# Order of the first twelve convolution steps in a two-layer hybrid trunk on eight cores

## What was changed

The twelve steps of chunks 0 to 3 are taken in another order: all three segments of chunks 0 and 1, then all three of chunks 2 and 3. Before, segments 0 and 1 of all four chunks came ahead of segment 2 of any. ScalarE's computing of h for segment 2 in the very first part is also placed 2 us earlier in its program order. The slots of the weights, their order in the stream and all later steps stay.

```diff
 def mix_steps(l, run):
-    steps = [("A", c, s) for c, s in ((0, 0), (1, 0), (0, 1), (1, 1), (2, 0), (2, 1), (3, 0), (3, 1), (0, 2), (1, 2), (2, 2), (3, 2))]
+    steps = [("A", c, s) for c, s in ((0, 0), (1, 0), (0, 1), (1, 1), (0, 2), (1, 2), (2, 0), (3, 0), (2, 1), (3, 1), (2, 2), (3, 2))]
...
             def h0_later(s):
                 for c in range(8):
-                    yield T("zb", 0, 0, 1, 0) + (4.0 if s == 2 else 20.0) + 0.5 * c
+                    yield T("zb", 0, 0, 1, 0) + (2.0 if s == 2 else 20.0) + 0.5 * c
                     h0(s, c)
```

## What the kernel has to compute

```python
for l in range(DEPTH):                                  # 2 layers
    h = x * (1.0 + sc1) + sh1
    z = h @ w_in[l] + b_in[l]                           # zb, zc, zx, zu, zv, zp, zg
    y_a = (zb * causal_dwconv(zc * zx, conv_a[l])) @ w_a_out[l]
    y_b = spatial_gating(gelu(zu), gelu(zv), ...) @ w_b_out[l]
    y_c = multiscale_pool(zp, w_pool[l], pool_scale[l])
    merged = g_a * y_a + g_b * y_b + g_c * y_c
    x = layer_norm(ALPHA * x + gt1 * (merged @ w_o[l]), ln1_g[l], ln1_b[l])
    h = x * (1.0 + sc2) + sh2
    up_a, up_g = split(h @ w_up[l] + b_up[l])
    f = gelu(causal_dwconv(up_a, conv_ffn[l]) + conv_ffn_b[l]) * up_g
    x = layer_norm(ALPHA * x + gt2 * (f @ w_down[l]), ln2_g[l], ln2_b[l])
```

## Where the time went without the edit

| what | value |
|---|---|
| time, median of 3 runs | 2472.89 us |
| profiled execution: its time, its span on the slowest core | 2473.5 us, 2472.0 us |
| TensorE matmul busy | 2378.3 us (96%) |
| VectorE busy | 1837.0 us (74%) |
| ScalarE busy | 1326.5 us (54%) |
| chain that ended last, TensorE share | 70% |
| granted TensorE clock on that core | 0.995 |
| TensorE waiting on streamed weights, whole span | 9.3 us in 6 waits, longest 4.9 us |

### One profiled run, no edit

The page is one execution under the profiler, slowest core; times in us unless marked ns, Lnnn a source line. Parts: engine busy times, 40 slices in busy tenths (PEclk is TensorE's granted clock), DMA queues, the critical chain, the costliest instruction groups (busy, mean ns, idle before and its releaser), DMA issues.

```text
span 2472.0 us, 49498 instructions; the slowest of 8 cores (2459.0 to 2472.0 us)
## 1 busy us (share of the span) xinstructions
PE 2378.3 (96%) x15872; PEld 1535.5 (62%) x15872; DVE 1837.0 (74%) x3644; ACT 1326.5 (54%) x2465; POOL 195.8 (8%) x365
## 2 busy tenths in 40 slices
PE   1999999999999999999999999999999999999997
PEld 0656666666666666666665666666666566666665
DVE  4678768986778887987678855897666885588756
ACT  4434546895433555897443333588633333458844
POOL 0110000000001000010001000000000100100000
PEclk9999999999999999999999999999999999999999
DMA  9737764583426773475393735245415174544411
GB/s 262 119 73 158 169 158 73 125 193 72 78 52 131 169 179 78 86 143 111 89 186 78 143 62 102 50 76 100 69 18 103 34 133 74 97 72 88 73 26 70
DMA packets 79437, 257.65 MB, mean 104 GB/s; under 512 B 9040, under 2 KB 21328, under 8 KB 79184
## 3 DMA queue, kind: packets, MB, share of 16 engines
q0 software_dynamic: 46944, 170.41, 40.9%
q1 hardware_dynamic: 32240, 84.07, 10.5%
HBM read 416.39 MB, written 8.46 MB: 172 GB/s over the span
## 4 chain that ended last, share of the span: by engine, by line
PE 70%; DVE 11%; issue 7%; ACT 6%; DMA 3%; SPq 1%; DVEq 1%; POOL 0%; ACTq 0%; POOLq 0%
PE PS L481 70%; DVE segs L932 5%; ACT segs L707 3%; DVE big L932 1%; DMA wsl<-wstream 1%; SPq L1425 1%; ACT L707 1%; DMA xT<-xs 1%; DVE rows L929 1%; DVE stat L1038 1%; ACT rows L707 1%; DVE lns L929 1%; DMA rows<-wada 1%; DVEq L274 1%; DVE xT L932 1%
## 5 line engine op out<-in xcount | busy, mean ns | idle before, releaser
L481 PE MATMUL PS<-hT,wsl 128*128 128x362 bf16 (+9 forms) x9312 | 1467.3, 312 | 65.2 <-ACT hT L707 49.6
L481 PEld LDWEIGHTS PS<-hT,wsl 128*128 128x128 bf16 x9312 | 903.3, 98 | 540.8 <-issue 79.4
L481 PE MATMUL PS<-big,wsl 128*128 128x298 bf16 (+6 forms) x3264 | 521.2, 311 | 0.0
L481 PEld LDWEIGHTS PS<-big,wsl 128*128 128x128 bf16 x3264 | 319.2, 98 | 164.1 <-issue 1.3
L932 DVE SCALAR_TENSOR_TENSOR segs<-segs,vecs_s 128x362 f32<-128x362 f32 (+5 forms) x528 | 305.5, 579 | 37.3 <-ACT segs L707 4.1
L707 ACT ACTIVATE segs<-PS,vecs_s 128x364 f32<-128x364 f32 (+14 forms) x456 | 247.0, 542 | 136.6 <-PE PS L481 115.4
L932 DVE SCALAR_TENSOR_TENSOR big<-PS,vecs_s,segs 128x362 bf16<-128x362 f32 (+13 forms) x444 | 253.8, 578 | 87.4 <-PE PS L481 66.5
L707 ACT ACTIVATE segs<-segs,vecs_s 128x298 f32<-128x298 f32 (+5 forms) x528 | 295.4, 579 | 39.4 <-DVE segs L932 16.6
L707 ACT ACTIVATE segs<-PS,hb 128x362 f32<-128x362 f32 (+6 forms) x288 | 156.1, 549 | 286.9 <-PE PS L481 253.4
L1367 POOL DMA_DIRECT2D wsl<-wstream x278 | 150.7, 545 | 1741.3 <-PE PS L481 1651.9
L932 DVE SCALAR_TENSOR_TENSOR segs<-segs,PS 128x362 f32<-128x362 f32 (+6 forms) x288 | 147.8, 515 | 147.5 <-PE PS L481 109.7
(11 more groups left out here) (93 smaller groups left out, 1664.4 us busy)
## 6 DMA issues: line engine op xcount, KB each, us to landing
wsl<-wstream POOLq DMA_DIRECT2D x278, 512.0 KB, 7.7
rows<-wada SPq DMA_DIRECT2D x83, 512.0 KB, 5.9
rows<-wstream POOLq DMA_DIRECT2D x46, 512.0 KB, 7.1
big<-wada SPq DMA_DIRECT2D x13, 512.0 KB, 21.6
rows<-xs SPq DMA_DIRECT2D x8, 576.0 KB, 3.6
rows<-wpool SPq DMA_DIRECT2D x8, 512.0 KB, 13.6
xT<-xs SPq DMA_DIRECT2D x2, 1448.0 KB, 32.7
rows<-bv SPq DMA_DIRECT2D x4, 512.0 KB, 7.3
```

What stands on the lines that cost most here:

```text
L481: return p.e.matmul(out, lhsT, rhs, start=start, stop=stop)
```

## A guess before measuring

The prediction took TensorE to bound this stretch, without a gap from its first matmul to the first V step. New waits of +3.3 and +3.6 us less 2.7 us of weight waits gave +4.2 us: 2476.8 us, range 2471.5 to 2481.

## On the chip

Run time stayed within half a per cent, up by 0.28%.

The changed kernel takes 2478.71 us (median of 12 runs) against 2472.49 us for the kernel before in the same comparison. The ratio is 1.0028, with a 95% interval of 1.0018 to 1.0037: slower by about 6.9 us. The forecast was 2476.8 us.

A forecast was written before the change was run, and what follows sets the result against it.

The forecast's parts named there:

- Waits for h: Start of layer 1: TensorE newly waits for h of segment 2, about 3.3 us, then 3.6 us the second time.
- The arrival of TensorE: First start of layer 1: TensorE reaches segment 2 at about 677.4 us and its eighth matmul a microsecond later.
- The gain: Chunk 4's weight waits of 1.61, 0.27 and 0.78 us should go, 2.7 us in all; slot 15's waits stay.
- The start: At the very start of the kernel, h of segment 2 was expected in time, or a microsecond late.
- Nothing is given back later: After the changed steps, TensorE's own chain has no slack to give back the +4.2 us.
- No change within 0.2%: Outcome class for the whole kernel's time, given chance 0.55; the forecast of 2476.8 us was called near its edge.
- The prediction's own way to 2480 us: Loading x for segment 2 or VectorE's normalisation backlog holds TensorE 1 to 2 us longer at each of three places: slower.

The follow-up runs named there:

- run 1: Not a follow-up experiment: the later pass through layers 0 and 1 within one kernel execution; its layer 1 section took 39.2 us before the change, 45.4 us after.

## Afterwards

### Why the prediction was nearly right, and what was mis-sized

In this part a number for a stretch of TensorE's timeline is a mean over the eight cores of the profiled execution, cut at the starts of the same matmuls before and after, unless a core is named.

**The main cause.** Where layer 1 begins, h of segment 2 comes out of the normalisation about 20 us after TensorE has begun the new part. The new order wants it after four conv steps, at 15 us; the old order wanted it after eight, at 30 us. TensorE waits, and behind the wait its granted clock falls from 1.00 to 0.50 (2.4 to 1.2 GHz) in one window of 5 us. The twelve steps grew by 5.7 us in run 0 and by 6.2 us in run 1, 11.9 us together. With the new order in layer 0 alone both were back at their old times (38.1 and 39.2 us) and the kernel took 2467.8 us, ratio 0.9982 to the kernel before; with it in layer 1 alone they were 43.6 and 45.3 us.

**Waits for h: the mechanism right, the size a little low.** The prediction gave 3.3 and 3.6 us of new waiting. On every core of the changed kernel the eighth matmul of segment 2 begins 4.1 and 4.0 us later than the unhindered order would have it. With the wait filled by extra matmuls, so that the clock stayed up, the steps were longer than before by the same 4.1 and 4.0 us. The arrival of TensorE was put 0.7 us too late in run 0: the forecast added up the 4.02 us that the timeline shows for one step, but the next matmul starts 3.86 us after the step does. Starts have to be subtracted, not lengths added. In run 1 it was 0.3 us too late, and the difference of the two times used there, 1882.4 and 1878.9 us, is 3.5 and not 3.6 us.

**The term that was missing: the clock.** The prediction priced a wait at its own length. Filling both waits with 48 matmuls that compute nothing needed brought the kernel from a ratio of 1.0028 to 1.0007 and cut the two sets of twelve steps by 1.6 and 2.2 us. That is the clock's share, 3.8 us. It isn't certain on each core: in the changed kernel core 2 had the same waits in run 1 and kept 1.00, and its steps took 43.4 us where those of the seven others took 45.5 to 46.0 us. The Trainium skill (TensorE: Matmul & The Clock Gate, HAM oscillation) describes a kernel whose waits for data, some 3 to 5 us each, bring its clock down again and again. Here the clock came down behind shorter waits, none above 2.06 us, at both starts of layer 1.

**The gain: right place, wrong size.** The prediction took off three waits for weights of conv chunk 4, 1.61, 0.27 and 0.78 us, 2.7 us in all as core 6 had them, and said that the wait for the last conv chunk's weights, which take the place of V weights, would stay. In the first mixing part the stretch from the first V step to the end of the V and conv steps shrank by 5.0 us, from 79.9 to 74.9 us. It held three things. The waits at chunk 4 went, 1.4 us. The wait for the last chunk's weights shrank from 3.7 to 1.9 us. And the clock no longer fell behind it on any core: the 64 matmuls there took 10.63 to 12.02 us on six cores before and 9.32 us on all after, 1.4 us less in the mean. The wait shrank because its load starts earlier. GpSimd issues that load right behind a small operation for V block 7 that itself waits for VectorE; on core 6 the operation started 12.2 us after TensorE's V step of block 7 before, and 10.2 us after it in the changed kernel. So VectorE lagged less. The missing waits at chunk 4 are not the reason: cores 3 and 7 had next to none before, and their operation started 12.3 and 12.6 us after the step, no sooner than on the others. What in the new order lets VectorE keep up stays open.

**The start.** The prediction expected h of segment 2 in time or a microsecond late there. The twelve steps took 0.9 us more in the mean, but on core 5, where VectorE waited for segment 1 of x until 59.45 us, they took 51.9 us against 47.0 us before: its waits for h added up to 2.3 us, and the two windows from 70 to 80 us had a granted clock of 0.85 and 0.81. With ScalarE's h put back by 2 us the mean cost grew by a further 2.4 us.

**Nothing is given back later: wrong by about 1.7 us.** The forecast said that TensorE's chain has no slack later on. In layer 1 run 0, before the change, TensorE waited 1.7 us for VectorE on every core soon after the V and conv steps. With the new order in layer 1 this wait is gone on every core. That fits a TensorE that arrives some 6 us later, but it wasn't tested by itself.

**The sum.** Predicted +3.3 + 3.6 - 2.7 = +4.2 us; measured by stretches +5.7 + 6.2 + 0.9 - 5.0 = +7.8 us, and about 6.9 us in the time. Added to the 2472.89 us that stood before it, +4.2 us gives 2477.1 us and not quite the 2476.8 us of the forecast. The direction and the places held, and the time, 2478.7 us, lies in the range (2471.5 to 2481 us). That it lies so near is in part luck: the clock, priced at nothing, added 3.8 us, and a gain 2.3 us larger than forecast and the 1.7 us given back took about as much off again. "No change within 0.2%" was given 0.55 and "slower" 0.38. The time came out 0.28% slower, with an interval of 0.18 to 0.37%, so by that line it lies between the two and nearer to slower. The prediction's own way to 2480 us, x or VectorE holding TensorE 1 to 2 us longer at each of the three places, came true in small part: the waits for h were 0.8 and 0.4 us longer than forecast, and on core 5 the start was late by x.

### What to carry to other kernels

Before moving work up in TensorE's order, compare when its input is ready with when TensorE will get there, both as distances from the start of the same stretch; a weight place that comes free earlier is worth little if the operand isn't there. Here a new wait of some 4 us on a busy TensorE cost its length and, in the mean, half as much again for the clock; a weight wait that shrank by 1.9 us gave back 1.4 us of clock besides. Here the order could have been chosen per layer: the early segment 2 pays in layer 0, whose h does not wait for a normalisation, and costs in layer 1. With the new order in layer 0 alone the kernel was some 4.5 us faster than before.

### What the runs showed of the hardware

- The clock fell after waits with no long gap among them. In run 1 the longest single gap on core 5 was 0.75 us and the six gaps added up to 2.9 us, with single matmuls in between; the window behind them had a granted clock of 0.50. On core 2 nearly the same gaps left it at 1.00.
- Useless work on TensorE can pay: 48 added matmuls of 346 and 362 columns, 7.5 us of busy time, made the kernel about 5 us faster, because they stood where TensorE would have waited.
- Whether the clock falls differs from core to core and run to run with the same program. In the profile before, six cores lost clock behind one weight wait and two did not: the 64 matmuls behind it took 12.02 us on the slowest core (core 6, 2472.0 us), 10.63 us on the fastest (core 3, 2459.0 us) and 9.32 us on cores 4 and 7. So 1.4 us of the 13 us between the slowest and the fastest core come from there.
